# Scoring both heads of a pair on the two halves of the array in a hybrid attention step

**Trace summary.** How to read it: one execution, slowest core, us unless ns; L and a number is a source line. 1 busy time by engine, 2 the same in 40 slices (tenths; PEclk the granted TensorE clock), 3 DMA queues, 4 the chain that set the end, 5 groups by cost and what they waited for, 6 DMA issues and landing times. The chain is left out here.

```text
span 1048.8 us, 16106 instructions
## 1 busy us (share of the span) xinstructions
PE 973.2 (93%) x5590; PEld 841.2 (80%) x5590; DVE 562.3 (54%) x996; ACT 465.3 (44%) x901; POOL 329.8 (31%) x271
## 2 busy tenths in 40 slices
PE   4999999999999999989899999989987599999995
PEld 3888789898878989887789998778865478888874
DVE  5546656655766676556666656667654122223321
ACT  6435454444645443355455335555455312223222
POOL 3234552222445321244451214443005402111201
PEclk9999999999999999999999999999985589999998
DMA  7212112111111202121121111110053315354211
GB/s 247 58 56 84 58 48 62 49 34 46 68 59 35 80 21 62 32 72 66 38 57 47 42 41 58 68 51 30 28 164 132 115 31 165 121 161 124 90 61 40
DMA packets 98422, 76.16 MB, mean 73 GB/s; under 512 B 7394, under 2 KB 91618, under 8 KB 98210
## 3 DMA queue, kind: packets, MB, share of 16 engines
q1 hardware_dynamic: 97186, 70.89, 21.8%
q10 hardware_dynamic: 1152, 4.19, 1.3%
HBM read 61.69 MB, written 21.76 MB: 80 GB/s over the span
## 5 line engine op out<-in xcount | busy, mean ns | idle before, releaser
L682 PE MATMUL proj_bank<-h_hi,w_hi 128*128 128x384 f32 (+1 forms) x768 | 282.1, 367 | 0.0
L684 PE MATMUL proj_bank<-h_hi,w_lo 128*128 128x384 f32 (+1 forms) x768 | 253.9, 331 | 0.0
L683 PE MATMUL proj_bank<-h_lo,w_hi 128*128 128x384 f32 (+1 forms) x768 | 253.8, 330 | 0.0
L1377 DVE TENSOR_TENSOR split<-sc_bank,split 128x512 fp32r<-128x512 f32 (+1 forms) x160 | 101.8, 636 | 171.0 <-ACT split L1069 170.4
L682 PEld LDWEIGHTS proj_bank<-h_hi,w_hi 128*128 128x128 f32 x768 | 146.8, 191 | 23.2 <-issue 18.0
L683 PEld LDWEIGHTS proj_bank<-h_lo,w_hi 128*128 128x128 f32 x768 | 147.4, 192 | 3.2 <-issue 3.2
L1069 ACT ACTIVATE split<-sc_bank 128x512 fp32r<-128x512 f32 (+1 forms) x160 | 87.7, 548 | 134.3 <-PE sc_bank L792 129.4
L684 PEld LDWEIGHTS proj_bank<-h_hi,w_lo 128*128 128x128 f32 x768 | 146.6, 191 | 0.0
L1625 POOL TENSOR_TENSOR work<-work 128x896 f32<-128x896 f32 (+3 forms) x64 | 95.9, 1502 | 129.7 <-DVE work L1409 129.7
L792 PE MATMUL sc_bank<-consts,work 128*128 128x128 f32 x576 | 94.7, 285 | 12.6 <-DVE split L1377 8.7
L1409 DVE TENSOR_TENSOR_SCAN work<-work 128x896 f32<-128x896 f32 (+3 forms) x64 | 94.0, 1469 | 20.5 <-ACT work L1084 20.5
(11 more groups left out here) (161 smaller groups left out, 1637.7 us busy)
## 6 DMA issues: line engine op xcount, KB each, us to landing
w_raw<-in_w_in_dram SPq DMA_DIRECT2D x64, 256.0 KB, 2.9
out_dram<-stage SPq DMA_DIRECT2D x32, 192.0 KB
gated<-in_x_prompt_dram SPq DMA_DIRECT2D x8, 512.0 KB, 9.1
kc<-in_cache_k_sb_dram SPq DMA_DIRECT2D x64, 64.0 KB, 1.9
vc<-in_cache_v_sb_dram SPq DMA_DIRECT2D x64, 64.0 KB, 1.9
kc<-in_cache_k_dil_dram SPq DMA_DIRECT2D x32, 128.0 KB, 2.5
wo_raw<-in_w_out_dram SPq DMA_DIRECT2D x16, 256.0 KB, 2.6
vc<-in_cache_v_dil_dram SPq DMA_DIRECT2D x32, 128.0 KB
```

The costliest lines, as they stand in the source:

```text
L682: mm(o, w_hi[s][:, k, :], h_hi[:, k, c0:c0 + n_all], start=(k == 0), stop=False)
L683: mm(o, w_hi[s][:, k, :], h_lo[:, k, c0:c0 + n_all], start=False, stop=False)
L684: last = mm(o, w_lo[s][:, k, :], h_hi[:, k, c0:c0 + n_all], start=False, stop=(k == NK - 1))
L1377: ve.tensor_tensor(a_lo[:, k % 2, 0:n], turn_bank(name, ("T", k))[:, 0:n], a_hi[:, k % 2, 0:n].bitcast(F32), ALU.subtract).then_inc(low_se ...
```

**Old kernel.**

- median of 2 runs: 1050.02 us (1048.89 to 1051.14)
- the profiled execution, its time: 1050.61 us
- its span, first to last instruction: 1048.8 us
- granted TensorE clock, mean: 0.959
- PE busy: 973.2 us, 93%
- DVE busy: 562.3 us, 54%
- ACT busy: 465.3 us, 44%
- POOL busy: 329.8 us, 31%

**Reference program.**

```python
h = rmsnorm(x, pre_w)
q_sb, k_sb, v_sb, g_sb, q_dl, k_dl, v_dl, g_dl = in_projection(h, w_in)     # 8 + 8 heads of 64
# stick-breaking: query t sees keys s < t
z = q_sb @ k_sb.T * 64 ** -0.5 + bias
log_keep = where(mask, log_sigmoid(-z), 0)
a = where(mask, exp(log_sigmoid(z) + reverse_cumsum(log_keep, later keys only)), 0)
o_sb = a @ v_sb
# dilated with ALiBi: three windows (128,1), (512,4), (2048,16), joined by their denominators
o_dl = combine([softmax(q_dl @ k_dl.T * 64 ** -0.5 - slope * distance, window) @ v_dl ...])
y = concat(headnorm(o_sb) * norm_w * silu(g_sb), headnorm(o_dl) * norm_w * silu(g_dl))
out = x + rmsnorm(y @ w_out, post_w)
```

**Modification.**

- A piece is a block of queries against at most 512 keys, of both heads. The order of blocks is 6, 7, 5, 4, 3, 2, 1, 0. `score` makes six products per piece, the heads in turn for each of the three products, head 0 into `sc_bank` 0 and head 1 into `sc_bank` 1.
- Rows, turn steps and folds go by head within a block or group: steps (head 0, group 3), (head 1, group 3), (head 0, group 2) and so on.
- The mask product is gone. DVE applies the mask while it copies the diagonal block, as an operation of its own with a 128 x 128 table of bounds.
- Both heads' rows have places of their own in `work`; only block 4 of head 0 shares the place of block 6 of head 0. Both distance tables have places too, and are loaded together in slot 26.
- To make room, `gated` shrinks from eight tiles to two (one per kind). Finished chunks of y are stored into the rows of the output y_prompt (`keep`), of which the output stage reads them back for each block of tokens (`load_y`) before it writes the block's result there.
- The lead pieces begin in slot 25 in place of 28. The units of the phase "late" are dealt out 1.2 times as fast.

```diff
-ROWS = [(h, n) for h in range(2) for n in (6, 7, 4, 5, 2, 3, 0, 1)]
-STEPS = [(h, g, c) for h in range(2) for g in (3, 2, 1, 0) for c in range(g + 1)]
+PAIRS = (6, 7, 5, 4, 3, 2, 1, 0)
+ROWS = [(h, n) for n in PAIRS for h in range(2)]
+PIECES = [(n, c) for n in PAIRS for c in range(n // 4 + 1)]
+NPIECES = 2 * len(PIECES)
+STEPS = [(h, g, c) for g in (3, 2, 1, 0) for h in range(2) for c in range(g + 1)]
-FOLD_OF = [(0, 1), (0, 0), (1, 1), (1, 0)]
+FOLD_OF = [(0, 1), (1, 1), (0, 0), (1, 0)]
...
+ROW_OFF[0, 4] = ROW_OFF[0, 6]
+FREE_AT = {(h, n): (-1, STEP_END[(h, n // 2)]) for h, n in ROWS}
+FREE_AT[0, 4] = (0, STEP_END[(0, 3)])
+FREE_AT[0, 6] = (-1, STEP_END[(0, 2)])
...
-OWN_ROWS = {1: 4, 2: 5, 4: 6, 5: 7, 8: 8, 11: 9, 15: 10, 18: 11, 20: 12, 22: 13, 23: 14, 25: 15}
-LEAD_ROWS = {28: 0, 31: 1, 35: 2, 38: 3}
-LEAD_FROM = 28
+PIECE_SLOT = [-15, -12, -9, -6, 2, 5, 8, 11, 14, 17, 20, 22]
+LEAD_FROM = NS + PIECE_SLOT[0]
+ROW_SLOT = [PIECE_SLOT[PIECES.index((n, n // 4))] + h for h, n in ROWS]
...
-SHARE = {..., "late": shares(UNITS_LATE, False), ...}
+SHARE = {..., "late": shares(UNITS_LATE, False, 1.2), ...}
...
-        gated = sb("gated", [P, 8, SEQ])
+        gated = sb("gated", [P, 2, SEQ])
...
+            def keep(ph, br, i, j):
+
+                c = 1 - j
+                sp.wait_ge(gated_set, 2 * (ph - 1) + j + 1)
+                hold(sp, "sp")
+                dst = mixed[bass.ds(i + 4 * br, 1), :, 4 * c:4 * c + 4, :].rearrange("e p t c -> (e p) t c")
+                sp.dma_start(dst, gated[:, br, chunk_of(ph, j)].rearrange("p (t c) -> p t c", t=4)).then_inc(y_kept, 16)
...
+            def load_y(n):
+
+                t, b = TOKENS[n], n % 2
+                if n >= 2:
+                    sp.wait_ge(yh_set, n - 1)
+                    sp.wait_ge(yl_set, n - 1)
+                sp.dma_start(y_in[:, b], mixed[0:7, :, t, :].rearrange("e p c -> p e c")).then_inc(y_loaded[b], 16)
...
-            def score(kind, i, r):
+            def score(kind, i, p):
...
-                    mm(o, q_hi[br][rows, qq], k_hi[br][rows, kk], start=True, stop=False)
-                    if br == 0 and c == n // 4:
-                        mm(bank[:, P * n:P * n + P], mask_r[:, 0, :], mask_r[:, 1, :],
-                           start=False, stop=False, skip_group_check=True)
-                    mm(o, q_hi[br][rows, qq], k_lo[br][rows, kk], start=False, stop=False)
-                    last = mm(o, q_lo[br][rows, qq], k_hi[br][rows, kk], start=False, stop=True)
-                last.then_inc(scored, 1)
+                n, c = PIECES[p]
+                if p == 0:
                     pe.wait_ge(big_free, NBIG * a + 6)
+                if not (before(a, 1) and p == 0):
+                    pe.wait_ge(copied, NPIECES * a + 2 * p)
+                cols = piece_columns(p)
+                qq, kk = slice(P * n, P * n + P), slice(512 * c, 512 * c + cols)
+                for x, (q, k) in enumerate(((q_hi, k_hi), (q_hi, k_lo), (q_lo, k_hi))):
+                    for h in range(2):
+                        rows = slice(HD * h, HD * h + HD)
+                        last = mm(sc_bank[:, h, 0:cols], q[br][rows, qq], k[br][rows, kk], start=(x == 0), stop=(x == 2))
+                        if x == 2:
+                            last.then_inc(scored, 1)
...
-                    pe.wait_ge(probable, NROWS * (ph - 1) + 8 * h + 8 - 2 * g)
+                    pe.wait_ge(probable, NROWS * (ph - 1) + max(ROWS.index((h, 2 * g)), ROWS.index((h, 2 * g + 1))) + 1)
...
-            def copy_scores(kind, i, r):
+            def copy_scores(kind, i, p):
...
+                for h in range(2):
+                    r = ROWS.index((h, n))
+                    when, step = FREE_AT[h, n]
+                    if c == 0 and not (before(a, 1) and when < 0):
+                        dve.wait_ge(turned, NSTEPS * (a + when) + step)
+                    dve.wait_ge(scored, NPIECES * a + 2 * p + h + 1)
+                    row = row_tile(r)[:, 512 * c:512 * c + cols]
+                    if kind == "sb":
+                        b, past = small[:, 20 + h:21 + h], cols - P if final else cols
+                        if past:
+                            ins = ve.tensor_scalar(row[:, 0:past], sc_bank[:, h, 0:past], b, LINEAR, ALU.add, ALU.min)
+                        if final:
+                            ins = ve.scalar_tensor_tensor(row[:, past:cols], sc_bank[:, h, past:cols], b, mask_t[:], ALU.add, ALU.min)
+                        ins.then_inc(copied, 1)
+                        continue
+                    hold(dve, "dve")
+                    low = small[:, 4 + r % 4:5 + r % 4] if c == 0 else small[:, r % 4:r % 4 + 1]
+                    at = 1024 - P * (n + 1) + 512 * c
+                    ins = ve.tensor_tensor_reduce(out=row, in0=sc_bank[:, h, 0:cols], in1=tables[:, h, at:at + cols],
+                                                  scale=1.0, scalar=3.0 * FAR, op0=ALU.add, op1=ALU.min, accum_out=low)
+                    ins.then_inc(row_min if c == 1 else copied, 1)
+                if kind == "dl" and c == 1:
+                    for h in range(2):
+                        r = ROWS.index((h, n))
+                        dve.wait_ge(row_min, 8 * i + r + 1)
+                        ve.tensor_tensor(small[:, 4 + r % 4:5 + r % 4], small[:, 4 + r % 4:5 + r % 4], small[:, r % 4:r % 4 + 1], ALU.min)\
+                            .then_inc(copied, 1)
...
+                        if j == 0 and not before(ph, 2):
+                            dve.wait_ge(y_kept, 32 * (ph - 1))
...
+                gp.tensor_tensor(y_lo[:, b, 0:7], y_in[:, b], y_hi[:, b, 0:7].bitcast(F32), ALU.subtract)
+                gp.tensor_tensor(y_lo[:, b, 7], gated[:, 1, t * P:t * P + P], y_hi[:, b, 7].bitcast(F32), ALU.subtract)\
```

More of the change, by code:

```diff
@@ L142, in slot_cost @@
     cost = 0
-    for _, r in rows_at(s, 0):
-        cost += 3 * P * (ROWS[r][1] + 1)
+    for _, p in pieces_at(s):
+        cost += 3 * piece_columns(p) + 300
     if not first:
@@ L150, in slot_cost, with shares @@
     return cost
-def shares(units, first):
+def shares(units, first, haste=1.0):
     start = LEAD_FROM if first else 0
@@ L160, in shares @@
         used += own[x]
-        want = total * (x + 1) / len(own) - used
+        want = total * min(1.0, haste * (x + 1) / len(own)) - used
         begin = n
@@ L167, in shares @@
     return [[]] * start + out
-SHARE = {"first": shares(UNITS_FIRST[FIRST_V:], True), "main": shares(UNITS, False), "late": shares(UNITS_LATE, False), "last": [last_units(s) for s in range(NS)]}
+SHARE = {"first": shares(UNITS_FIRST[FIRST_V:], True), "main": shares(UNITS, False), "late": shares(UNITS_LATE, False, 1.2), "last": [last_units(s) for s in range(NS)]}
 def finished(units):
@@ L355, in hymba_step @@
         folded = sem("folded")
+        y_kept = sem("y_kept")
+        y_loaded = [sem(f"y_loaded{b}") for b in range(2)]
+        row_min = sem("row_min")
         wo_in = [sem(f"wo_in{b}") for b in range(2)]
@@ L502, in projection_traffic @@
                         store_rows(ph, br, i, kind, j)
+                    elif kind == "M":
+                        if not before(ph, 2):
+                            keep(ph, br, i - 1, j)
                     elif kind in TILE and j == 0:
@@ L625, in _ @@
             load_keys(1)
+            for j in range(2):
+                keep(2 * NPAIR, 0, NPAIR - 1, j)
             sp.wait_ge(big_done, NBIG * 8)
@@ L885, in attention @@
                         turn_rows(ph, s // 2, units, units_before)
-                    for off, r in rows_at(s, 0):
-                        if off == 0 or lead:
-                            score(*row_of(kind, i, off), r)
+                    for off, p in pieces_at(s):
+                        if lead if off else not first:
+                            score(*row_of(kind, i, off), p)
                     project(ph, SHARE[units][s], units, units_before)
@@ L1132, in attention @@
                     for off, r in rows_at(s, 1):
-                        if off == 0 or not last:
+                        if not (last if off else first):
                             soften(*row_of(kind, i, off), r)
@@ L1138, in attention @@
                         k_, i_ = row_of(kind, i, off)
-                        if k_ == "sb" and not (off == 1 and last):
+                        if k_ == "sb" and not (last if off else first):
                             probability(i_, r)
@@ L1386, in copy_scores @@
                     dve.wait_ge(bias_set, i + 1)
-                if h == 1:
-                    dve.wait_ge(turned, NSTEPS * a + STEP_END[(0, n // 2)])
-                elif not before(a, 1):
-                    dve.wait_ge(turned, NSTEPS * (a - 1) + STEP_END[(1, n // 2)])
-                if kind == "sb":
-                    dve.wait_ge(scored, NROWS * a + r + 1)
-                    ve.tensor_scalar(row_tile(r), score_bank(r), small[:, 20 + h:21 + h], LINEAR, ALU.add, ALU.min)\
-                        .then_inc(copied, 1)
```

(19 more changed lines are left out.)

154 lines of the change are left out of this document (69 added, 85 removed).

**Effect.** Faster: a run takes 3.7% less time than it did.

The changed kernel takes **1010.91 us** (median of 2 runs, 1009.44 to 1012.39) against 1050.02: ratio 0.963, 95% interval 0.955 to 0.970. The forecast was 987, the range 970 to 1021. The profiled execution took 1012.39 us.

A forecast was written before the change was run, and what follows sets the result against it. The prediction took TensorE, all but full in seven of eight attention phases, as the bound: 1050.6 - 74 (scores and masks) + 9 (chain stalls in sb phases) + 1 (y tiles) = 987 us, range 970 to 1021.

The forecast's parts named there:

- Scores and masks before: 184 us: TensorE's score products in the eight phases before the change: 155 us of scores plus 29 us of sb mask products.
- The pairs: 107 us: TensorE's cost of scoring both heads per visit, eight phases, full overlap assumed; saving 77 us, 74 after a deduction.
- the lower bound itself: Both heads' streams overlap fully, six weight loads go one after another at 0.10 us: 13.3 us a phase, 107 for eight.
- The rivals without overlap: The halves do not overlap in score visits; only masks and visits are saved, 41 us: 1020 us, chance 18%.
- with a drain inside a visit: Rival: each of five half changes in a score visit drains TensorE, 0.20 us each, 96 us: 1116 us, chance 6%.
- A microsecond off TensorE is a microsecond off the time: In 657 us of attention phases TensorE is all but full, so its saving shortens the time until the next engine binds.
- the chain rival: VectorE's and ACT's chain becomes the bound; sb phases keep their 97 to 99 us: 1012 us, chance 12%.
- The chain: 0 to 2 us of stall in each sb phase, 9 us in three: Head 0's block 4 row, slot 11 score to slot 16 turn: 10 to 13 us; 3 us more per sb phase.
- SP's new wait: SP waits for the gated chunk ahead of stage stores and G weights; costed with the y tiles at 1 us together.
- VectorE: 28 us more: More copies in sb and dl phases add 28 us of VectorE over eight phases, beside TensorE; about 66 of 87 us in sb.
- Late haste: nothing: Dealing the "late" units out 1.2 times as fast in the last sb phase: nothing net, within 4 us.
- y tiles: 1 us: Storing y chunks each phase and reading them back in the output stage costs 1 us, 0 to 5; 20 GB/s more DMA.

The follow-up runs named there:

- e5: The changed kernel with both heads' score products on the lower half of the array (head 1 computed from head 0's rows): 1045.59 us.
- e6: The kernel before, with the mask product left out and the mask applied in VectorE's copy: 1038.68 us, ratio 0.990.
- e1: The changed kernel without the window copies (2 MB at the start of each sb phase), those output rows left out: 988.12 us.
- e7: The changed kernel with the window copies cut into 256 KB parts, each issued behind a load of weights, all bytes moved: 988.04 us.
- e8: As e7, with the last piece of the rows of block 4 scored in slot 10 in place of 11: 985.66 us.
- e9: The kernel before, without the four window copies, those output rows left out: 1048.36 us, ratio 0.999.
- e10: As e8, with SP's wait for the first gated chunk and its store behind the load of the V weights: 985.31 us.
- e4: The changed kernel with all three score products of head 0, then all three of head 1: 1009.40 us, ratio 0.963.

**Why the prediction was right in direction and 24 us too low.**

**Scores and masks before: 184 us.** Confirmed for the parts that were tested: the row in sb without mask takes 1.58 us for 1.59.

**The pairs: 107 us.** Too high. The step that failed is the lower bound itself, six weight loads one after another at 0.10. Loads on opposite halves run together, so a piece costs what one head cost: 6 x (0.90 + 0.20) + 2 x (0.72 + 0.55 + 0.48 + 3 x 0.20) = 11.3 us a phase, 90 in eight. By the same way of costing the saving is 184 - 90 - 3 = 91 us and not 74; TensorE's busy time fell by 81, part of it at the lower clock. "TensorE: Matmul & The Clock Gate" of the Trainium skill, Part 3, had it: products on different row groups start some 4 ns apart; the records show 3 to 5. What the forecast worked out from that rule, some 5 us more, was itself too small: it counted the loads saved in the 512 pieces alone. With the narrow pieces (0.67 to 0.51, 0.62 to 0.36, 0.60 to 0.30) it comes to some 16 us, which is nearly all of the 17 that were missing. "TensorEngine Tiling (Array Packing)" of the Trainium skill, Key Properties, says that different tiles can load weights and multiply in parallel, and the trace agrees, two loads at once. e5 prices it: 49 us of TensorE's time, 35 of the kernel's. The rivals without overlap and with a drain inside a visit are out. The sign that the forecast named, starts of the two heads 0.10 to 0.12 us apart, did not come.

**A microsecond off TensorE is a microsecond off the time.** It holds only as long as nobody is next. e6 shows it on the unchanged schedule: 21.7 us less of TensorE, 9.4 less of time. In the sb phases VectorE's order was the next thing by a small margin; the 2 to 3 us of waits there in the earlier trace rows were the sign, and the argument went over it. This is the chain rival in mild form. In the dl phases there was no wait before and there are three now, 1.4, 1.0 and 3.1 us, at the end of each, all for a low part on VectorE:

```profile
252.77 0.55 PE L757 MATMUL sc_bank<-consts,turn 128*128 128x128 f32 x3 [1.38 <-DVE split L1403]
256.43 0.52 PE L815 MATMUL sc_bank<-consts,work 128*128 128x128 f32 x3 [1.04 <-DVE split L1403]
267.43 0.39 PE L835 MATMUL o_bank<-split,v_st 128*128 128x256 f32 x1 [3.12 <-DVE split L1403]
```

They stay in e1, e7 and e8. That is some 5.6 us a phase, 17 in three, for which the forecast had nothing. A dl phase takes 88 to 91 us from M0 to M0 and not the forecast 82.

**The chain: 0 to 2 us of stall in each sb phase, 9 us in three.** This is the largest part of what put the forecast 24 us too low. It measured 32.3 us in four phases (8.06, 8.97, 6.82, 8.42), and 5.4 at the first turn, which I had not looked at. The forecast named the place, the waiting instruction and the weight splits ahead of the difference on POOL; what it lacked is the load that these splits wait for, and the copy ahead of that load. (The 5.4 us at the first turn stay in e1 and e7, so they are not the copy's; their cause was not looked into.) With the copies spread, the chain from the score in slot 11 (285.24) to the turn (298.89) takes 13.7 us, of which 3.7 are the stall: my 10 to 13 us for the chain was nearly right, and the five slots are 10.0 us and not 11. With the copy in its way the same chain takes 19.0. e9 shows that the copy was free before, or nearly: K ended behind it, and the difference behind the splits had 13 slots to its turn. The 23 us are the product of both, a need that moved ahead of a transfer's end and a chain that had lost its slack. Which of the two alone would have cost how much was not tried.

**SP's new wait.** The wait for the gated chunk stands ahead of the load of the V weights and not, as I wrote, of the G weights. The load is issued 14.8 us into the phase for it. e10 shows that this costs nothing with the copies spread. With the long copy in place the first sb phase, which has no such wait, answers it: the V weights were issued at 93.1, landed 30 us later, 1 us behind the end of the copy (122.3), and the wait in slot 16 was 8.06 us there too.

**VectorE: 28 us more.** It was 17 (562.3 to 579.1). In an sb phase VectorE is busy 60.8 of 90 us, 68%, far from the 85% that were to be the sign of its being the bound; that TensorE waits for it all the same is a matter of its order.

**Late haste: nothing.** Right for 1.2 against 1.3; at 1.1 it would be 5 us slower. The last sb phase gave only 0.6 us, for its own copy, from about 619 to 659; with the copies spread it gives 10.

**y tiles: 1 us.** Behind the last M0 the time is 0.7 us shorter than before, and the output stage moves 128 GB/s for 114: 14 more, 20 were forecast. POOL's low part became 2.09 and 0.45 us for 2.36.

**The sum again.** In the forecast's terms the saving was some 91 us for 74, and what eats it up some 51 for 10. Read from the profiles, which is bookkeeping and no second proof: 1050.6 less 81 of busy time, plus 43 of idle time, 1012. With the copies spread the kernel comes to 988, the forecast's 987, but that is luck: busy time is 87 us less where 74 were forecast, and idle time 25 us more where 10 were, and the two errors hide each other.

**What to carry to other kernels.**

When a change shortens the busiest engine's work, don't only ask what becomes the bound: list for every transfer and every chain the slots between ready and needed, before and after, and start with the largest transfer in the queue, even if it belongs to nothing near the change. A bulk copy that shares a queue with loads on demand is to be cut into parts and put behind the loads; here e7 took 23 us off with that alone. And a wait can come from an engine's order of instructions and not from its load: POOL was busy a third of the time.

**What was not expected of the hardware.**

Two products on opposite halves of the array, with their weight loads, cost what one costs, whichever way they are ordered: in e4 a product that is fourth in order started 0.33 us ahead of the second. (Part 3 of "TensorE: Matmul & The Clock Gate" in the Trainium skill says that products start strictly in program order; the records of e4 differ.) A DRAM-to-DRAM copy of 2 MB in packets of 64 KB holds a queue for 40 us, some 50 GB/s, and can block the issue of the next load for 13 us; the same bytes in packets of 1 KB take 44 us and block the issuing engine for 30. And waits have an echo in the clock: a wait of 9 us was followed by 6 us at half speed. All in all some 131 us of the span are at half speed after the change, 86 before, and 103 with the copies spread (mean granted clock 0.948).
